# Feed-forward gate and up products with the weights stationary and the tokens moving, in a hybrid retention and attention layer

### What is the reference?

```python
def rms_norm(x, g):
    xf = x.astype(jnp.float32)
    y = xf * lax.rsqrt(jnp.mean(xf * xf, axis=-1, keepdims=True) + RMS_EPS)
    return (y * g.astype(jnp.float32)).astype(x.dtype)
...
        mix = jnp.concatenate([ret, att], axis=-1) @ w_out[l]
        x = x + rms_norm(mix, g_post_mix[l])
        h = rms_norm(x, g_pre_ffn[l])
        f = (jax.nn.silu(h @ w_gate[l]) * (h @ w_up[l])) @ w_down[l]
        x = x + rms_norm(f, g_post_ffn[l])
```

### What was edited?

From the second unit on, gate and up are computed transposed: 128 weight columns are stationary and h2T moves over all 256 tokens, so that a unit has 96 products of 256 columns where it had 48 of 512, and the result comes with feed-forward columns on partitions, as `down` needs it. The transposes of `turn_a` stay for the first unit alone. The norm factor then goes by column: two products of a matrix of ones with a diagonal of factors (`turn_rows`, placed between the two halves of the first unit's product for chunk 1) put the 256 factors on all partitions, VectorE copies them to `norm_rows`, and multiplies gate and up by them, ahead of the Silu and of the gated product. Some tensors are laid out anew, and some semaphores are shared, to make place.

```diff
-    x1, h2, gain_mix, gain_post, row_sq, h2T, down_raw, silu, arow, aT = row(
+    x1, h2, gain_mix, gain_post, row_sq = row(
         after("mixrow"), ("x1", [OWN_CHUNKS, DM], F32), ("h2", [OWN_CHUNKS, DM], F32), ("gain_mix", [DM], F32),
-        ("gain_post", [DM], F32), ("row_sq", [DM], F32), ("h2T", [2, KT, OWN], F32R), ("down_raw", [2, 2, DM], F32),
-        ("silu", [2, FW], F32), ("arow", [2, OWN_CHUNKS, FW], F32), ("aT", [2, 2, 2, OWN], F32R))
+        ("gain_post", [DM], F32), ("row_sq", [DM], F32))
+
+    h2T = sb("h2T", [P, 2, KT, OWN], F32R, after("row_sq") + 64)
+    down_raw, silu, arow, aT = row(
+        after("row_sq") + 512 + 64 * OWN, ("down_raw", [2, 2, DM], F32),
+        ("silu", [2, FW], F32), ("arow", [OWN_CHUNKS, FW], F32), ("aT", [2, 2, 2, OWN], F32R))
+    g_norm, g_silu, u_norm, a_cols, norm_rows, diag, ones = row(
+        after("aT"), ("g_norm", [2, OWN], F32), ("g_silu", [2, OWN], F32), ("u_norm", [2, OWN], F32), ("a_cols", [2, OWN], F32),
+        ("norm_rows", [OWN], F32), ("diag", [OWN_CHUNKS, P], F32), ("ones", [P], F32))
...
-    GU_BANK = lambda j, a: 4 + GU_AT[j, a] % 3
+    GU_BANK = lambda j, a: 4 + a + 2 * (j % 2)
+    TURN_BANK, ROWS_BANK = 4, 7
...
-            def gate_up(j, a):
-                o = GU_AT[j, a]
-                if o >= 3:
-                    pe.wait_ge(S["act_done"], o - 2)
-                own(P_FFN + j, h2T, "gu_done", a, GU_BANK(j, a))
-
-            def turn_a(j):
-                pe.wait_ge(S["act_done"], GU_AT[j, 1] + 1)
-                if j >= 1:
-                    pe.wait_ge(S["a_lo"], j)
+            def gate_up(j, up):
+
+                if j == 1:
+                    pe.wait_ge(*((S["rows_copied"], 1) if up else (S["h2_lo"], 4)))
+                elif j == 2:
+                    pe.wait_ge(*((S["act_done"], 2) if up else (S["a_lo"], 1)))
+                else:
+                    pe.wait_ge(S["u_scaled" if up else "g_scaled"], j - 2)
+                w = panel(P_FFN + j)
+                pe.wait_ge(S["w_lo"], 2 * (P_FFN + j) + 2)
+                for f in range(2):
+                    cols = slice(up * FW + f * P, up * FW + (f + 1) * P)
+                    last = products(ps[:, GU_BANK(j, up), f * OWN:(f + 1) * OWN], lambda s, k: w[:, s, k, cols], lambda m, k: h2T[:, m, k, :],
+                                    range(KT), True, True)
+                last.then_inc(S["gu_done"], 1)
+
+            def turn_rows():
+
+                pe.wait_ge(S["ones_done"], 1)
+                pe.wait_ge(S["h2_lo"], 4)
+                for a in range(OWN_CHUNKS):
+                    pe.wait_ge(S["diag_done"], a + 1)
+                    last = nc.tensor.matmul(ps[:, ROWS_BANK, a * P:(a + 1) * P], ones[:], diag[:, a], start=True, stop=True)
+                last.then_inc(S["rows_turned"], 1)
+
+            def turn_a():
+                pe.wait_ge(S["act_done"], 2)
                 for a in range(OWN_CHUNKS):
                     for f in range(2):
-                        last = nc.tensor.transpose(ps[:, 7, (2 * f + a) * P:(2 * f + a + 1) * P], arow[:, j % 2, a, f * P:(f + 1) * P], ident[:])
+                        last = nc.tensor.transpose(ps[:, TURN_BANK, (2 * f + a) * P:(2 * f + a + 1) * P], arow[:, a, f * P:(f + 1) * P], ident[:])
                 last.then_inc(S["a_rows"], 1)
...
                 pe.wait_ge(S["h2_lo"], 3 + half)
                 own(P_FFN, h2T, "gu_done", 1, GU_BANK(0, 1), half * KT // 2, (half + 1) * KT // 2)
+                if half == 0:
+                    turn_rows()
             for j in range(1, UNITS):
                 gate_up(j, 0)
-                turn_a(j - 1)
+                if j == 1:
+                    turn_a()
                 gate_up(j, 1)
                 if j + 1 < UNITS:
                     down(j - 1)
-            down(UNITS - 2, [(0, 0), (0, 1)])
-            turn_a(UNITS - 1)
-            down(UNITS - 2, [(1, 0)])
+            down(UNITS - 2, [(0, 0), (0, 1), (1, 0)])
             down(UNITS - 1, [(0, 0), (0, 1)])
             down(UNITS - 2, [(1, 1)])
             down(UNITS - 1, [(1, 0), (1, 1)])
...
-            def gated(j, a):
-                o = GU_AT[j, a]
-                act.wait_ge(S["gu_done"], o + 1)
-                if o >= 2:
-                    act.wait_ge(S["act_done"], o - 1)
+            def first_silu(a):
+                act.wait_ge(S["gu_done"], a + 1)
                 act.wait_ge(S["x1_root"], a + 1)
-                nc.scalar.activation(silu[:, o % 2], ps[:, GU_BANK(j, a), 0:FW], ACT.Silu, scale=rstd[:, 2 + a:3 + a]).then_inc(S["silu_done"], 1)
+                nc.scalar.activation(silu[:, a], ps[:, GU_BANK(0, a), 0:FW], ACT.Silu, scale=rstd[:, 2 + a:3 + a]).then_inc(S["silu_done"], 1)
+
+            def gate_silu(j):
+                act.wait_ge(S["g_scaled"], j)
+                if j >= 2:
+                    act.wait_ge(S["cols_done"], j - 1)
+                nc.scalar.activation(g_silu[:], g_norm[:], ACT.Silu).then_inc(S["g_gated"], 1)
 
             def a_high(j):
-                act.wait_ge(S["a_rows"], j + 1)
                 if j >= 2:
                     act.wait_ge(S["down_done"], 2 * (j - 1))
-                copy(aT[:, j % 2, 0], ps[:, 7].rearrange("p (f n) -> p f n", f=2)).then_inc(S["a_hi"], 1)
-
-            gated(0, 0)
-            gated(0, 1)
+                if j:
+                    act.wait_ge(S["cols_done"], j)
+                    copy(aT[:, j % 2, 0], a_cols[:]).then_inc(S["a_hi"], 1)
+                else:
+                    act.wait_ge(S["a_rows"], 1)
+                    copy(aT[:, 0, 0], ps[:, TURN_BANK].rearrange("p (f n) -> p f n", f=2)).then_inc(S["a_hi"], 1)
+
+            first_silu(0)
+            first_silu(1)
             split(2 * (P_FFN + 2))
             split_down(0)
             for j in range(1, UNITS):
                 if 1 < j < UNITS - 1:
                     split(2 * (P_FFN + j + 1))
-                gated(j, 0)
+                gate_silu(j)
                 a_high(j - 1)
                 if j + 1 < UNITS:
                     split(2 * (P_FFN + j + 1) + 1)
                 split_down(j)
-                gated(j, 1)
             a_high(UNITS - 1)
...
-            def gated(j, a):
-                o = GU_AT[j, a]
-                dve.wait_ge(S["silu_done"], o + 1)
+            def first_gated(a):
+                dve.wait_ge(S["silu_done"], a + 1)
+                V.scalar_tensor_tensor(arow[:, a], ps[:, GU_BANK(0, a), FW:], rstd[:, 2 + a:3 + a], silu[:, a], ALU.mult, ALU.mult).then_inc(S["act_done"], 1)
+
+            two = lambda bank: ps[:, bank].rearrange("p (f n) -> p f n", f=2)
+            by_token = norm_rows[:].unsqueeze(1).broadcast_to([P, 2, OWN])
+
+            def gate_norm(j):
+                dve.wait_ge(S["gu_done"], 2 * j + 1)
                 if j >= 2:
-                    dve.wait_ge(S["a_rows"], j - 1)
-                V.scalar_tensor_tensor(arow[:, j % 2, a], ps[:, GU_BANK(j, a), FW:], rstd[:, 2 + a:3 + a], silu[:, o % 2], ALU.mult, ALU.mult).then_inc(S["act_done"], 1)
+                    dve.wait_ge(S["g_gated"], j - 1)
+                V.tensor_tensor(g_norm[:], two(GU_BANK(j, 0)), by_token, ALU.mult).then_inc(S["g_scaled"], 1)
+
+            def up_gated(j):
+                dve.wait_ge(S["gu_done"], 2 * j + 2)
+                if j >= 2:
+                    dve.wait_ge(S["cols_done"], j - 1)
+                V.tensor_tensor(u_norm[:], two(GU_BANK(j, 1)), by_token, ALU.mult).then_inc(S["u_scaled"], 1)
+                dve.wait_ge(S["u_scaled"], j)
+                dve.wait_ge(S["g_gated"], j)
+                if j >= 2:
+                    dve.wait_ge(S["a_lo"], j)
+                V.tensor_tensor(a_cols[:], u_norm[:], g_silu[:], ALU.mult).then_inc(S["cols_done"], 1)
 
             def a_low(j):
                 dve.wait_ge(S["a_hi"], j + 1)
-                V.tensor_tensor(aT[:, j % 2, 1], ps[:, 7].rearrange("p (f n) -> p f n", f=2), aT[:, j % 2, 0].bitcast(F32), ALU.subtract).then_inc(S["a_lo"], 1)
-
-            gated(0, 0)
-            gated(0, 1)
+                src = a_cols[:] if j else two(TURN_BANK)
+                V.tensor_tensor(aT[:, j % 2, 1], src, aT[:, j % 2, 0].bitcast(F32), ALU.subtract).then_inc(S["a_lo"], 1)
+
+            for a in range(OWN_CHUNKS):
+                dve.wait_ge(S["x1_root"], a + 1)
+                V.tensor_scalar(diag[:, a], ident[:], rstd[:, 2 + a:3 + a], None, ALU.mult).then_inc(S["diag_done"], 1)
+            first_gated(0)
+            dve.wait_ge(S["rows_turned"], 1)
+            V.tensor_copy(norm_rows[:], ps[:, ROWS_BANK, 0:OWN]).then_inc(S["rows_copied"], 1)
+            dve.wait_ge(S["rows_copied"], 1)
+            first_gated(1)
             split(2 * (P_FFN + 2))
             split_down(0)
             for j in range(1, UNITS):
                 if 1 < j < UNITS - 1:
                     split(2 * (P_FFN + j + 1))
-                gated(j, 0)
+                gate_norm(j)
                 a_low(j - 1)
                 if j + 1 < UNITS:
```

(14 more changed lines are left out.)

### What did one profiled run look like?

The page is one execution under the profiler, slowest core; times in us unless marked ns, Lnnn a source line. Parts: engine busy times, 40 slices in busy tenths (PEclk is TensorE's granted clock), DMA queues, the critical chain, the costliest instruction groups (busy, mean ns, idle before and its releaser), DMA issues.

```text
span 624.1 us, 8365 instructions; the slowest of 8 cores (617.7 to 624.1 us)
## 1 busy us (share of the span) xinstructions
PE 603.0 (97%) x3284; PEld 491.1 (79%) x3284; DVE 316.6 (51%) x617; ACT 278.6 (45%) x443; POOL 29.3 (5%) x35
## 2 busy tenths in 40 slices
PE   6999999999999999999999999799999999999995
PEld 4888888788778778778888887688888888888884
DVE  4884333332442443343357764857865555555424
ACT  4776333443434343344246342247844455555322
POOL 0000000000000000000000004410000000000000
PEclk7999999999999999999999997899999999999999
DMA  7971131012131221211465938469566665555201
GB/s 184 334 235 67 67 119 67 35 59 95 52 101 51 77 77 53 100 51 56 122 212 196 258 86 244 159 190 313 196 212 203 200 200 184 181 165 185 100 0 67
DMA packets 53381, 86.61 MB, mean 139 GB/s; under 512 B 5600, under 2 KB 34528, under 8 KB 53088
## 3 DMA queue, kind: packets, MB, share of 16 engines
q1 hardware_dynamic: 52912, 86.07, 43.3%
q10 hardware_dynamic: 432, 0.03, 0.0%
HBM read 79.25 MB, written 6.83 MB: 138 GB/s over the span
## 4 chain that ended last, share of the span: by engine, by line
PE 90%; DMA 5%; DVE 2%; issue 1%; ACT 1%; SPq 1%; POOLq 0%; POOL 0%; DVEq 0%
PE ps L441 74%; PE ps L481 6%; DMA raw<-in_w_in 4%; PE ps L448 2%; PE ps L518 2%; PE ps L502 1%; DMA v_far<-v_rows 1%; PE ps L776 1%; PE ps L507 1%; PE ps L542 1%; PE ps L527 1%; ACT ring L820 1%; PE ps L699 1%; PE ps L536 0%; DVE stat L1438 0%
## 5 line engine op out<-in xcount | busy, mean ns | idle before, releaser
L441 PE MATMUL ps<-ring,hT 128*128 128x512 f32 x672 | 167.8, 400 | 0.0
L441 PEld LDWEIGHTS ps<-ring,hT 128*128 128x128 f32 x672 | 122.5, 188 | 35.4 <-issue 8.8
L441 PE MATMUL ps<-ring,h2T 128*128 128x512 f32 x528 | 124.7, 392 | 0.3 <-DVE h2T L1515 0.3
L441 PEld LDWEIGHTS ps<-ring,h2T 128*128 128x128 f32 x528 | 98.2, 188 | 20.5 <-DVE h2T L1515 0.5
L441 PE MATMUL ps<-ring,hT_own 128*128 128x512 f32 x288 | 75.6, 423 | 4.7 <-DVE ring L1266 4.7
L820 ACT ACTIVATE ring<-raw,gain_cols 128x512 fp32r<-128x512 f32 x104 | 66.8, 714 | 17.1 <-DMA raw<-in_w_in 17.1
L441 PEld LDWEIGHTS ps<-ring,hT_own 128*128 128x128 f32 x288 | 57.9, 205 | 19.1 <-issue 3.9
L1193 DVE SCALAR_TENSOR_TENSOR ring<-raw,gain_cols,ring 128x512 fp32r<-128x512 f32 x96 | 65.5, 745 | 2.4 <-ACT ring L820 2.3
L441 PE MATMUL ps<-down_w,aT 128*128 128x512 f32 x264 | 62.1, 390 | 0.0
L441 PEld LDWEIGHTS ps<-down_w,aT 128*128 128x128 f32 x264 | 49.4, 188 | 10.7 <-DVE aT L1551 0.5
L1137 ACT ACTIVATE silu<-ps,rstd 128x256 f32<-128x256 f32 x22 | 10.4, 474 | 85.2 <-PE ps L441 82.1
(11 more groups left out here) (198 smaller groups left out, 648.4 us busy)
## 6 DMA issues: line engine op xcount, KB each, us to landing
down_raw<-in_w_down SPq DMA_DIRECT2D x11, 1024.0 KB, 8.9
raw<-in_w_gate SPq DMA_DIRECT2D x20, 512.0 KB, 5.1
raw<-in_w_up SPq DMA_DIRECT2D x20, 512.0 KB, 6.9
xin<-in_x SPq DMA_DIRECT2D x16, 512.0 KB, 3.9
xT<-in_xT SPq DMA_DIRECT2D x14, 512.0 KB, 3.4
raw<-in_w_in SPq DMA_DIRECT2D x4, 1024.0 KB, 9.5
raw<-in_w_out SPq DMA_DIRECT2D x4, 1024.0 KB, 6.9
v_rows<-v_out SPq DMA_DIRECT2D x10, 256.0 KB, 2.1
```

What stands on the lines that cost most here:

```text
L441: last = nc.tensor.matmul(dst, stationary(s, k), moving(m, k), start=start and k == ks[0] and n == 0, stop=stop and k == ks[-1] and n == 2)
```

### What were the times without the change?

| | |
|---|---|
| time, median of 3 (lowest to highest) | 628.73 us (627.77 to 629.29) |
| the profiled execution | 626.12 us, span of its slowest core 624.1 us |
| TensorE busy (PE) | 603.0 us, 97% of the span |
| VectorE (DVE), ScalarE (ACT), GpSimd (POOL) busy | 316.6, 278.6, 29.3 us |
| gate and up products of the feed-forward part | 528, busy 124.7 us |
| down products | 264, busy 62.1 us |
| chain that ended last | PE 90%, DMA 5%, DVE 2% |
| TensorE in the 40 us from 440 to 480 us | busy 40.0 us, granted clock 1.00 |
| longest idle time of TensorE behind 380 us | 3.98 us, ending at 401.12 us, before the transposes of `mixrow` |

### What happened to the run time?

Run time went up by 0.89%.

The changed kernel takes 635.12 us (633.46 to 636.19) beside 629.01 us for the kernel before in the same comparison: ratio 1.0089, 95% interval 1.006 to 1.0119, about 5.6 us slower by the ratio and 6.1 by the two medians.

The account below looks back on a forecast made before the run. The prediction took TensorE to bound the feed-forward stage and summed 4.6 + 4.8 + 2.9 + 0.2 - 0.4 = +12.1 us onto 628.7, giving 640.8 us, between 635.5 and 644.5.

Parts of the forecast that it names:

- The price of the 256-column products: Ten feed-forward units: 960 products of 256 columns at 0.122 us replace 480 of 512 and the transposes, +4.6 us.
- the four transposes: In each feed-forward unit, four transposes taking 0.35 us are removed, counted for ten units.
- The new wait: After the first half of chunk 1's product, TensorE idles from 440.0 to about 444.8 us for chunk 1's norm factor, +4.8 us.
- the two products of ones: Between the halves of the first unit's product for chunk 1, the products themselves add 0.2 us.
- The low clock: Behind the new idle time, TensorE's granted clock falls to 0.51 and 0.64 in two 4 us stretches, +2.9 us.
- The claim that nothing would make it up: Behind the new wait everything is TensorE-bound, so its 4.8 us are never made up.
- The added VectorE work: In the feed-forward units, about 1.4 us more VectorE work a unit fits its idle time.
- the end, where the transposes between the last down products went: At the end of the feed-forward stage, the transposes between the last down products go, -0.4 us.
- the term of the products: Ten feed-forward units: 117.1 us of 256-column products against 112.5 us of 512-column products and transposes, +4.6 us.
- The forecast of the other side: Feed-forward stage: 256-column products cost exactly half, norm factor in time, only removed transposes remain, 624.8 us; faster had chance 0.04.

### Why the direction was right and the size wrong

**The main cause.** The change is slower because of one wait, not because of the transposed products. Before it can multiply gate and up by the norm factors, the kernel has TensorE multiply a matrix of ones by two diagonals of factors, in the middle of the first unit's product for the second chunk of tokens. VectorE makes the diagonals only after 5.38 us of splitting weights. TensorE idles 3.72 us and then runs at a low clock: the next 12 products take 3.99 us instead of 2.7. With these two products alone moved some 5.6 us later in TensorE's order, and all the transposed products kept, the kernel took 1.0002 times the time before (0.9981 to 1.0023). With the same kind of wait alone put into the kernel before, it took 1.009 times (1.0058 to 1.0122), as the whole change did with 1.0089.

**The price of the 256-column products: the step that failed.** The prediction charged +4.6 us for ten units, on the ground that 96 products of 256 columns cost more than the 48 of 512 and the four transposes that they replace. Measured from one unit's gate to the next, a unit takes 16.78 us beside 16.79 before. Only the second unit (unit 1), which keeps its transposes, is 0.3 us dearer, and all ten together cost about +0.2 us. Two sizes were off. The prediction took 0.122 us for a product of 256 columns from one group of 24, start to start 2.93 us. That group was the first of its kind, behind an idle time; later rows of the kernel before show another one:

```profile
78.02 2.90 PE L441 MATMUL ps<-ret_w,hT 128*128 128x256 f32 x24
80.76 11.36 PE L441 MATMUL ps<-ring,hT 128*128 128x512 f32 x48
```

That is 2.74 us for 24, 0.114 each, close to half of the 0.227 of 512 columns. In the changed kernel 96 in a row take 481.13 - 469.82 = 11.31 us, 0.118 each: 960 x 0.118 = 113.1 us, not 117.1. The other size is the four transposes: 0.35 us was the distance to the next group's first start. That group was the slower one, too (24 products took 470.96 - 465.41 = 5.55 us behind the transposes, 5.45 elsewhere), and transposes put back between gate and up lengthened a unit by 0.44 us. So per unit 470.96 - 459.61 = 11.35 us went (5.45 + 0.35 + 5.55) and 11.31 came. The prediction also took away eleven groups of transposes, ten in the units and one at the end, where the change removes ten in all: nine between gate and up of units 2 to 10 and one at the end. This slip of 0.35 us made its sum smaller.

**The new wait: right, and nearly right in size.** The prediction let TensorE idle 4.8 us until chunk 1's norm factor and its diagonal were there, with 0.2 us more for the two products of ones: 5.0 us. The idle time in the row is 3.72 us, but that isn't its whole cost. The first product of ones needs only chunk 0's diagonal, which VectorE had at 447.34 on the slowest core; the second waits until 448.10 for its own, behind GpSimd's factor at 447.78. From the first product of chunk 1 to the first of its second half the changed kernel takes 7.9 us, where the products between take 2.7: 5.2 us, at a clock that had begun to fall. With the hole filled by discarded products, at full clock, it is 5.0 us, as forecast.

**The low clock: right in kind, too large for the core that counts.** The prediction took 2.9 us from an earlier idle time of 3.98 us, behind which two windows showed 0.51 and 0.64. With useless products in the hole the clock stayed at 1.00 and the stage, from the first feed-forward product to the end of a core's span, was shorter than in the changed kernel by 1.3 to 2.6 us, depending on the core; by 1.3 on the slowest core of the changed kernel, whose window behind the hole shows 0.62 and the next one 1.00. So 2.9 us was near what some cores paid, and it was chance that the slowest one paid least. A granted clock of 1.00 is 2.4 GHz and one of 0.50 is 1.2 GHz. The Trainium skill's page "TensorE: Matmul & The Clock Gate" says, in its section "What's actually happening", that activity releases the throttle and an idle array goes back to the half rate; the traces agree, with 0.50 over 440 to 444 us on another core of the changed kernel, right behind the same hole.

**The claim that nothing would make it up.** It held: after the hole everything is bound by TensorE, with no further idle time of TensorE from unit 1 to the last down product. The added VectorE work fitted.

**The sum, on the slowest core.** The stage grew by 199.6 - 193.6 = 6.0 us: wait and products of ones 5.0, clock 1.3, the ten units 0.2, slightly slower products in unit 0 0.3, and the end, where the transposes between the last down products went, -0.8. The prediction had, in the same order, 5.0 (4.8 + 0.2), 2.9, 4.6, nothing and -0.4, in all 12.1; of its excess of 6.1 us, 4.4 lie in the term of the products and 1.6 in the clock. Without the term of the products its sum would have been 7.5 us, or 636.2 us beside the 635.12 measured.

**The forecast of the other side** (624.8 us) asked for both a product of 256 columns at exactly half the price of one of 512 and a norm factor in time. The first came nearly true (0.118 us, half of 512 columns being 0.1135), the second did not. Even with both, in the run with the later products of ones, nothing was gained: the 4.4 us that ten groups of transposes cost were paid out again by 960 products at 4.5 ns over half price, and the stage was 1.1 us longer than before, with a wait of 0.67 us for weights and 0.37 us of products of ones in it.

### What carries over to other kernels?

Take the price of an instruction from several of its groups and in a stretch like the one to come; the first group behind an idle time or behind another kind of work carries a share of its neighbour's cost, and 4 ns on 960 products made 3.8 us of this prediction's error. When a change puts a small product early in TensorE's order, look up when the slowest of its inputs is ready and what stands ahead of it in the producer's own order: here two tiny products cost some 6 us, and moving them behind work that was ready anyway left 1.1 us in the stage, which the times of the whole kernel do not resolve. Price such a wait from start to start: the idle time in one row (3.72 us) was less than what the wait cost even at full clock (5.0 us). And it costs more if the clock falls; price the clock as a range, for it differed by core.

### What did the runs show of the hardware?

- The same hole of 3.72 us cost between 1.3 and 2.6 us of clock on the eight cores of one execution (stages of 199.6 to 200.9 us against 198.3 to 198.4 with the hole filled). Work whose results are thrown away was enough to hold the clock at 1.00.
- Products of 256 columns did not come at one price: 0.114 us in groups of 24 behind and before products of 512, 0.118 us in an unbroken run of 96, and 0.122 us in a group of 24 behind an idle time. In windows inside such runs the weight loads were busy all the time, as this window of the changed kernel shows (PEld is the second busy time), while beside 512-column products of the kernel before they were busy 3.3 us of 4 (487 to 491 us):

```profile
488.00:492.00 4.00, 4.00 (x36) 4.00 (x35) 0.12 (x1) 0.00 (x0) 0.00 (x0) 1.00 0.97 338
```

  That the loads set the 0.118 us is an inference and was not tried. The Trainium skill's page "TensorE: Matmul & The Clock Gate", section "Back-to-back issue gap", says that in a stream of load and multiply pairs the spacing is set by both; the window fits that.
- In unit 0, which the change left as it was, 21 products of 512 columns took 4.90 us from start to start, 4.77 before. The tensors lie elsewhere in the changed kernel; what makes the 0.13 us was not tried and stays open.
